# Two of the eight square chunks of a dilated attention head computed with seven block products instead of eight

## The diff under test

- The head's order: group 3 first, by four plain entries, then groups 1 and 2 together as squares of 256 rows by 1024 columns, eight of them, two by the scheme of the up blocks. A head has 14 ring entries instead of 12. VectorE adds weights for two of them and combines the products; ScalarE copies v, which GpSimd did.
- The attention of the head before goes into the banks that the extra products use later, at entries 2, 3, 5, 6 instead of 2, 4, 6, 8. The norm's factor is applied to the squares, v and the factors of q and k instead of when PSUM is read.
- The start: loads of x and of weights are spaced by waits, x is transposed later, some matmuls on zeros are added, a mask comes in by a matmul instead of an addition by GpSimd.
- Seams: one split of the feed-forward's h moves ahead into the last up block, `mix_h` and the weight sums change places in the down pass, and the last square finishes one 128 x 512 part after another, with an addition and a store for each.

`ENTRIES` is std 0, 1, 2, 3, one 4, std 5, sum 4, one 6, sum 6, std 7. The core of the diff:

```diff
-A_HEAD, B_HEAD, OUT, UP, UP_BLOCKS, DOWN = 8, 12, 16, len(ENTRIES), FB // 4, len(DOWN_ENTRIES)
+B_ENTRIES = tuple(("all", j) for j in range(4)) + ENTRIES
+B_ONES = [e for e, (what, j) in enumerate(B_ENTRIES) if what == "one"]
+B_SUMS = [e for e, (what, j) in enumerate(B_ENTRIES) if what == "sum"]
...
+    if B0 <= c < BO0:
+        return B_ENTRIES[(c - B0) % B_HEAD][0]
...
+SPLIT_AT = [None] * 3 + [5] + [BLOCK_LAST[b - 2] + 4 for b in range(4, H_BLOCKS)]
...
-B_STEPS = (2, 4, 6, 8)
+B_STEPS = (2, 3, 5, 6)
...
-WARM = 20
+WARM, KEEP_WARM = 20, 8
...
-        def b_bank(g, odd):
-
-            return 4 + 2 * ((g + odd) % 2)
+        def b_bank(odd):
+
+            return 4 * (1 - odd)
...
+                        if j > 1:
+                            sp.wait_ge(w_in[j - 2], 16 * loads_of(c + j - 2))
                         load_x(j)
+                        if j > 1:
+                            sp.wait_ge(x_in[j - 1], 16)
                     free_slot(c + j, more)
...
+            def load_b_head(c, h):
+                pieces = ((0, HD, 0), (HD, HD, 1024), (256, VD, 2048))
+                for e, (what, j) in enumerate(B_ENTRIES):
+                    if what == "sum":
+                        continue
+                    slot = (c + e) % SLOTS
+                    free_slot(c + e)
+                    tall = 512 if what == "all" else 256
+                    rows = b_w_qkv[0, tall * j:tall * (j + 1), :].rearrange("(k p) c -> p k c", p=P)
+                    for at, n, first in pieces:
+                        if what == "all":
+                            cols = rows[:, :, 4096 * 2 + first:4096 * 2 + first + H * n][:, :, bass.ts(h, n)]
+                            sp.dma_start(tiles_of(w_raw, slot)[:, :, at:at + n], cols).then_inc(w_in[slot], 16)
+                        else:
+                            for g, tiles in enumerate((slice(1, 3), slice(0, 4, 3))):
+                                cols = rows[:, :, 4096 * g + first:4096 * g + first + H * n][:, :, bass.ts(h, n)]
+                                sp.dma_start(tiles_of(w_raw, slot)[:, tiles, at:at + n], cols).then_inc(w_in[slot], 16)
...
+            pool.wait_ge(x_in[1], 16)
...
-                pool.wait_ge(b_raw_act, 3 * h + 3)
-                pool.wait_ge(b_raw_dve, 3 * h + 3)
-                if h > 0:
-                    pool.wait_ge(b_pv, h)
-                nc.gpsimd.tensor_copy(b_v, b_raw[:, :, 256:512]).then_inc(b_vheld, 1)
...
+                if last:
+                    chunk_used(act, c + 6)
+                    split_h(layer, 2)
...
+            def b_take(c, h, odd, turn):
+                chunk_used(act, c, turn * B_TURN)
                 at_least(act, b_tqk, h)
                 at_least(act, b_vheld, h)
-                if is_turn(h, 0) and g == 0:
-                    act.wait_ge(r_rstd, 3)
-                nc.scalar.activation(b_raw[:, 2 * g, :], psum[:, b_bank(g, odd), :], ACT.Copy,
-                                     scale=r_r[:, 0:1]).then_inc(b_raw_act, 1)
+                nc.scalar.activation(b_raw[:, 4, :], psum[:, b_bank(odd), :], ACT.Copy).then_inc(b_raw_act, 1)
+
+            def b_take_p1(c, h, odd, turn):
+                chunk_used(act, c, turn * B_TURN)
+                nc.scalar.activation(b_raw[:, 0, :], psum[:, b_bank(1 - odd), :], ACT.Copy).then_inc(b_p1_out, 1)
 
             def b_squares(h):
-                act.wait_ge(b_raw_act, 3 * h + 3)
-                act.wait_ge(b_raw_dve, 3 * h + 3)
-                nc.scalar.activation(b_sq, b_raw[:, :, 0:256], ACT.Square).then_inc(b_sq_ready, 1)
-
-            def b_attend(j, h, steps):
+
+                act.wait_ge(b_raw_act, h + 1)
+                act.wait_ge(b_raw_dve, h + 1)
+                act.wait_ge(r_rstd, 3)
+                raw, sq, held = (t.rearrange("p (g m) c -> p g m c", m=M) for t in (b_raw, b_sq, b_v))
+                for m in range(M):
+                    act.wait_ge(b_summed, 4 * h + 2 * m + 2)
+                    nc.scalar.activation(sq[:, :, m, :], raw[:, :, m, 0:256], ACT.Square,
+                                         scale=r_r[:, m:m + 1]).then_inc(b_sq_ready, 1)
+                at_least(act, b_pv, h)
+                for m in range(M):
+                    ins = nc.scalar.activation(held[:, :, m, :], raw[:, :, m, 256:512], ACT.Copy, scale=r_r[:, m:m + 1])
+                ins.then_inc(b_vheld, 1)
...
+            def b_add_weights(c, to, turn):
+
+                dve.wait_ge(w_in[c % SLOTS], landed(c) + turn * b_turn_loads(c))
+                dve.wait_ge(lo_ready, lows(to - SLOTS) + turn * B_TURN)
+                sum_tiles(c, to)
...
+            def sum_tiles(c, to):
+
+                b, t = tiles_of(w_raw, c % SLOTS), tiles_of(w_raw, to % SLOTS)
                 chain.step(nc.vector.tensor_tensor(t[:, 0:2, :], b[:, 1::2, :], b[:, 0:1, :].to_broadcast([P, 2, 512]),
...
                         if DOWN_LAST_ONE[p] + 6 == e:
                             down_combine(layer, p)
                     if c + e < END:
                         split_up(c + e, 0)
-                    for b in range(2, H_BLOCKS):
-                        if BLOCK_LAST[b - 2] + 4 == e:
+                    if e + 1 in DOWN_FAST:
+                        add_weights(c + e + 1, c + e + 3, 0)
+                        mix_h(layer, DOWN_FAST.index(e + 1))
+                    for b in range(3, H_BLOCKS):
+                        if SPLIT_AT[b] == e:
                             split_h(layer, b)
                     for f, one in enumerate(DOWN_FAST):
-                        if one - 2 == e:
-                            mix_h(layer, f)
...
+            def add_last():
+
+                for i in range(2 * M):
+                    q, m = 2 + i // M, i % M
+                    r = resid[:, m, 512 * q:512 * (q + 1)]
+                    dve.wait_ge(last_part, i + 1)
+                    nc.vector.tensor_tensor(r, psum[:, down_bank(1, 1) + i, :], r, ALU.add).then_inc(out_ready, 1)
...
+            def b_combine(c, h, odd, turn):
+
+                u = b_raw[:, 0:4, :]
+                p1, p6, p7, p5 = (psum[:, b_bank(1 - odd) + i, :] for i in range(4))
+                at_least(dve, b_tqk, h)
+                at_least(dve, b_vheld, h)
+                dve.wait_ge(b_p1_out, h + 1)
+                chunk_used(dve, c, turn * B_TURN)
+                chain.step(nc.vector.tensor_tensor(u[:, 1, :], p6, u[:, 0, :], ALU.add))
+                chain.settle()
+                chain.step(nc.vector.tensor_tensor(u[:, 2, :], p5, u[:, 1, :], ALU.subtract))
+                chain.settle()
+                nc.vector.tensor_tensor(u[:, 1, :], p7, u[:, 1, :], ALU.add)
+                nc.vector.tensor_tensor(u[:, 3, :], u[:, 2, :], p7, ALU.subtract).then_inc(b_combined, 1)
+
+            def b_sum(c, h, odd, turn):
+
+                chunk_used(dve, c, turn * B_TURN)
+                dve.wait_ge(b_combined, h + 1)
+                for m in range(M):
+                    for g in range(2):
+                        i = 2 * g + m
+                        nc.vector.tensor_tensor(b_raw[:, i, :], psum[:, b_bank(odd) + i, :], b_raw[:, i, :],
+                                                ALU.add).then_inc(b_summed, 1)
...
+                chain.settle()
+                r = n_r.rearrange("p (g m s) -> p g m s", m=M, s=2)
+                chain.step(nc.vector.tensor_tensor(
+                    r, r, r_r.unsqueeze(1).unsqueeze(3).to_broadcast([P, G, M, 2]), ALU.mult))
...
+                    if e + LEAD + 1 == B_ONES[0]:
+                        b_add_weights(c + B_ONES[0], c + B_SUMS[0], turn)
+                    if e + LEAD + 2 == B_ONES[1]:
+                        b_add_weights(c + B_ONES[1], c + B_SUMS[1], turn)
...
+                    if e == 3:
+                        b_take(c + e, h, odd, turn)
+                    if e == B_HEAD - 2:
+                        b_combine(c + B_SUMS[-1], h, odd, turn)
+                    if e == B_HEAD - 1:
+                        b_sum(c + e, h, odd, turn)
...
+            def last_square(c, x, own):
+
+                for half, tiles in enumerate(((1, 2), (0, 3))):
+                    for m in range(M):
+                        for i, tile in enumerate(tiles):
+                            ins = product(x[i], m, c, tile, psum[:, own + 2 * half + m, :], False, i == 1)
+                        ins.then_inc(last_part, 1)
...
+                    if layer == 1 and e == DOWN - 1:
+                        last_square(c + e, x, own)
...
+            def b_entry_of(c, e, h, odd, turn):
+
+                what, j = B_ENTRIES[e]
+                own, other = b_bank(odd), b_bank(1 - odd)
+                if what == "all":
+                    moving(c, turn * B_TURN, range(4 * j, 4 * j + 4), 512, [(own, own + 1)], j == 0, j == 3)
+                    return
+                pe.wait_ge(lo_ready, lows(c) + turn * B_TURN)
+                x = [xT[:, 2 * j + i, :, :] for i in range(2)]
+                if what == "std":
+                    def taken():
```

(121 more changed lines are left out.)

207 lines of the change are left out of this document (104 added, 103 removed).

## The computation

```python
def dilated_attention(h, w_qkv, q_gain, k_gain, w_o, rel_bias):
    qkv = (h @ w_qkv).reshape(B, S, N_SW_GROUPS, SW_GROUP_COLS)
    for g, (window, dil) in enumerate(SW_GROUPS):
        q, k, v = jnp.split(qkv[:, :, g], [nqk, 2 * nqk], axis=-1)
        q = rmsnorm(q, q_gain[g]); k = rmsnorm(k, k_gain[g])
            ...
    o = alpha[0] * outs[0] + alpha[1] * outs[1] + alpha[2] * outs[2]
    return o @ w_o

def reference(...):
    for i in range(DEPTH):
        y = rmsnorm(h, ln_mix[i])
        h = h + (diff_attention(y, ...) if i % 2 == 0 else dilated_attention(y, ...))
        h = h + conv_ffn(rmsnorm(h, ln_ffn[i]), ...)
```

## Where the time went without the edit

| what | value |
|---|---|
| median time | 2549.54 us |
| profiled execution, its own time | 2548.21 us |
| its span | 2546.4 us |
| TensorE matmul busy | 2528.2 us (99%) |
| VectorE busy | 1909.3 us (75%) |
| ScalarE busy | 1363.5 us (54%) |
| mean busy share of the DMA queue that loads the weights | 56.1% |
| granted TensorE clock, mean | 0.998 |
| TensorE busy in 845 to 945 us (first layer, up to down) | 97.05 of 100 us |

### Profiler output for the unedited kernel

How to read it: one execution, slowest core, us unless ns; L and a number is a source line. 1 busy time by engine, 2 the same in 40 slices (tenths; PEclk the granted TensorE clock), 3 DMA queues, 4 the chain that set the end, 5 groups by cost and what they waited for, 6 DMA issues and landing times.

```text
span 2546.4 us, 33477 instructions
## 1 busy us (share of the span) xinstructions
PE 2528.2 (99%) x11967; PEld 2119.1 (83%) x11967; DVE 1909.3 (75%) x2139; ACT 1363.5 (54%) x1481; POOL 47.2 (2%) x46
## 2 busy tenths in 40 slices
PE   9999999999999999999999999999999999999999
PEld 7889888888888878888888888888888888887887
DVE  5566667898888988985656555556688888898897
ACT  5545555666666555555444344434566666555554
POOL 2000000000000000000000000000000000000000
PEclk9999999999999999999999999999999999999999
DMA  8555554646464556566555565553464645555654
GB/s 271 169 163 172 174 198 147 217 166 230 149 230 164 196 184 215 190 211 188 175 175 164 170 183 172 175 185 136 156 237 149 229 167 201 195 170 200 215 169 155
DMA packets 359034, 471.83 MB, mean 185 GB/s; under 512 B 15808, under 2 KB 212624, under 8 KB 358816
## 3 DMA queue, kind: packets, MB, share of 16 engines
q1 hardware_dynamic: 357248, 465.63, 56.1%
q0 software_dynamic: 1456, 4.89, 0.6%
q10 hardware_dynamic: 240, 0.10, 0.0%
HBM read 468.44 MB, written 3.68 MB: 185 GB/s over the span
## 4 chain that ended last, share of the span: by engine, by line
PE 91%; DVE 5%; ACT 2%; issue 1%; DMA 1%; SPq 0%; DVEq 0%; ACTq 0%
PE psum L1762 16%; PE psum L1764 16%; PE psum L1763 16%; PE psum L1654 12%; PE psum L1656 12%; PE psum L1655 12%; DVE w_lo L1041 2%; PE psum L1809 1%; ACT w_hi L635 1%; PE psum L1925 1%; DVE xT L1368 1%; DMA w_raw<-in_f_w_down 1%; PE psum L1611 1%; DVE phase L1314 0%; DVE phase L1320 0%
## 5 line engine op out<-in xcount | busy, mean ns | idle before, releaser
L635 ACT ACTIVATE w_hi<-w_raw 128x2048 fp32r<-128x2048 f32 (+1 forms) x328 | 599.8, 1831 | 417.2 <-PE psum L1764 317.9
L1041 DVE TENSOR_TENSOR w_lo<-w_raw,w_hi 128x2048 fp32r<-128x2048 f32 (+1 forms) x328 | 708.1, 2179 | 136.6 <-ACT w_hi L635 136.3
L1762 PE MATMUL psum<-w_hi,xT 128*128 128x512 f32 x1782 | 698.5, 392 | 7.3 <-DVE xT L1368 6.4
L1764 PE MATMUL psum<-w_hi,xT 128*128 128x512 f32 x1782 | 695.0, 390 | 0.0
L1763 PE MATMUL psum<-w_lo,xT 128*128 128x512 f32 x1782 | 694.7, 390 | 0.0
L1654 PE MATMUL psum<-w_hi,xT 128*128 128x512 f32 (+1 forms) x1520 | 573.1, 377 | 0.0
L1656 PE MATMUL psum<-w_hi,xT 128*128 128x512 f32 (+1 forms) x1520 | 565.1, 372 | 0.0
L1655 PE MATMUL psum<-w_lo,xT 128*128 128x512 f32 (+1 forms) x1520 | 564.4, 371 | 0.0
L1031 DVE TENSOR_TENSOR w_lo<-w_raw,w_hi 128x2048 fp32r<-128x2048 f32 (+1 forms) x192 | 402.0, 2111 | 170.8 <-ACT w_hi L624 170.2
L1762 PEld LDWEIGHTS psum<-w_hi,xT 128*128 128x128 f32 x1782 | 335.3, 188 | 81.5 <-DVE xT L1368 12.4
L1764 PEld LDWEIGHTS psum<-w_hi,xT 128*128 128x128 f32 x1782 | 335.3, 188 | 70.3
(11 more groups left out here) (188 smaller groups left out, 1770.7 us busy)
## 6 DMA issues: line engine op xcount, KB each, us to landing
w_raw<-in_f_w_up SPq DMA_DIRECT2D x352, 512.0 KB, 4.8
w_raw<-in_f_w_down SPq DMA_DIRECT2D x176, 512.0 KB, 5.1
w_raw<-in_a_w_qkv SPq DMA_DIRECT2D x96, 512.0 KB, 4.5
w_raw<-in_b_w_qkv SPq DMA_DIRECT2D x192, 256.0 KB, 3.5
w_raw<-in_b_w_qkv SPq DMA_DIRECT2D x96, 512.0 KB, 5.5
w_raw<-in_a_w_o SPq DMA_DIRECT2D x16, 1024.0 KB, 5.2
w_raw<-in_b_w_o SPq DMA_DIRECT2D x16, 1024.0 KB, 5.3
resid<-in_x SPq DMA_DIRECT2D x4, 512.0 KB, 10.8
```

The source lines that it names most:

```text
L635: nc.scalar.activation(w_hi[:, slot, cols], w_raw[:, slot, cols], ACT.Copy).then_inc(hi_ready, 1)
L1041: nc.vector.tensor_tensor(w_lo[:, slot, cols], w_raw[:, slot, cols], w_hi[:, slot, cols], ALU.subtract).then_inc(lo_ready, 1)
L1762: pe.matmul(o, xh, hi, start=start, stop=False)
L1764: return pe.matmul(o, xl, hi, start=False, stop=stop)
```

## Forecast, written ahead of the run

TensorE was taken to bound the dilated heads, so only fewer matmuls or less idle time help: 10.9 + 3 + 1 + 1.5 - 1 = 15.4 us saved, giving 2534 us, range 2527 to 2542.

## On the chip

New time over old: 1.0094, so slower.

The changed kernel takes 2575.89 us (median of 4 runs, 2574.11 to 2577.21) against 2549.78 us of the kernel before in the same comparison: a ratio of 1.0094, 95% interval 1.0079 to 1.0109. It is about 26 us slower. The profiled execution took 2574.11 us, with a span of 2572.3 us.

A forecast was written before the change was run, and what follows sets the result against it.

The forecast's parts named there:

- six matmuls fewer a head return 1.36 us: Dilated heads: TensorE does 282 matmuls instead of 288, saving 1.36 us a head, 10.9 us in eight heads.
- VectorE's additions stay hidden: Dilated heads: up-block density leaves room for 22 us of VectorE additions a head; the added ones are fewer.
- The attention's steps are closer together: Dilated heads: scores come one entry after the transposes instead of two; 1 us in all is allowed for waits.
- The strongest way to the other side: Head ends: TensorE waits 2.5 us a head, closer steps cost 0.5 more; 2557 us. Chance of slower: 0.03.
- The seams return 3 us: Up-to-down seams of both layers: the earlier split of h and new down-pass order return some 3 us of idle.
- the start 1: Kernel start: of 4.84 us of idle TensorE time, spaced loads may return 1 us.
- the end 1.5: After TensorE's last work, 4.48 us remain; storing the last square in parts should save 1.5 us.

The follow-up runs named there:

- the waits cut to 3.42 us: The changed kernel with only ScalarE's copy of the third group put ahead of the attention's step, VectorE's left behind its softmax part: 2571.84 us, ratio 1.0076.
- Waits of 0.85 us: The changed kernel with the attention's pieces at entries 2, 4, 6, 7 instead of 2, 3, 5, 6, copies unmoved: 2536.78 us, ratio 0.9945.

## Review

### Why the prediction was wrong

The main cause of the slowdown is the order of work in the queues of ScalarE and VectorE. The change puts the attention's softmax step at entry 3, the entry after which the products of the head's third group are copied out of their two PSUM banks. Both copies stand behind the softmax in their queues, and TensorE needs the banks half an entry later, where the kernel before left four entries. It stands idle seven times for 4.64 us, 32.5 us, which makes it some 35.5 us late, and it then works at half clock (a granted clock of 0.50) for a few microseconds each time, 11.5 us more. With nothing but the two copies put ahead of the softmax the kernel took 2528.8 us instead of 2575.9.

Point by point:

- TensorE bounds the dilated heads, and six matmuls fewer a head return 1.36 us, 10.9 us in all. The term was right, once the waits were gone. With the copies put first a head took 72.26 us against 73.61 before, 1.35 us less, and dilated attention with its projection 682.3 us against 693.0, 10.8 us less.
- VectorE's additions stay hidden. Right. VectorE works 52.6 us in a head of 72.26 us, 11 more than before, and with the copies first TensorE is busy for all of the head.
- The attention's steps are closer together, with three small copies to do in between, and 1 us in all is allowed for waits. This is the step that failed. It looked at whether each piece of attention has time before the next one, and that was so. It did not look at what else stands at the same entry in the same queue. In the second head's trace the softmax takes from 1221.9 to 1228.7 us; what the copies behind it read was ready at 1219.9, and TensorE wanted the banks at 1224.6. The waits were 32.5 us instead of 1. With the attention's pieces at entries 2, 4, 6, 7 and the copies left alone, the kernel took 2536.8 us, so it was the new place of the softmax that made the two meet.
- The half clock behind a wait was not in the sum at all. With the waits filled with matmuls whose result nobody reads, the clock stayed at 1.00 and the kernel took 2564.4 us, 11.5 us less than the changed kernel.
- The strongest way to the other side was to be a wait of 2.5 us at each head's end, and 0.5 us for the closer steps. The place was wrong: there is no wait at the head's end. The cost was all in the closer steps, 6.5 us a head in seven heads.
- The seams return 3 us, the start 1, the end 1.5. The directions were right, the sizes were off, and at the seams the way was another. By marks in the traces of the kernel before and of the one with the copies first, the stretch up to the end of the first output projection gave 3.8 us (416.64 less 412.84), the two feed-forwards 2.0 and 2.2 us without the end, and the end 1.0 us (4.48 us after the last matmul became 3.5). In the first 25 us the idle time fell from 4.84 to 1.42 us. Part of the start is clock: from 12 to 25 us the granted clock was 0.87 before and 1.00 after. Which of the changes at the start did it is not shown. At the seams the prediction counted on idle time. But that was mostly moved: the one wait of a down pass (2.95 us in the first layer, 3.44 in the second) became five of 0.6 us further down the pass, 3.0 us. The seam's clock of 0.98 became 1.00, and that leaves the clock as the larger part of the gain. So the seam term of 3 us came near the measured 4.2 in part by luck. This is read from the profiles, and no run took the seams alone.

With the copies first the kernel took 2528.8 us, 5 us under the 2534 forecast and inside the range. By the two spans it gained 19.8 us where the sum had 15.4: the start gave 2.8 us more than forecast, the seams 1.2 more, the end 0.5 less, and of the 1 us allowed for waits almost nothing was used.

### What to carry to other kernels

When a step moves in a software pipeline, or when banks are to be used again sooner, list for each engine everything that its queue holds at the new place. Put first what another engine is already waiting for or will need soonest, and put work that itself has to wait, like a softmax between two engines, behind it. Spare time of an engine says nothing here: ScalarE was idle for 5.5 us while the copy in its queue was ready. A wait of TensorE of several microseconds is to be priced with the half clock behind it, here about 1.6 us on top of a wait listed as 4.6 us, and shortening a wait does not have to shorten that part.

### What the runs showed of the hardware

- Each of the seven waits of 4.64 us was followed by 5 to 10 matmuls 0.427 us apart instead of 0.227, at a granted clock of 0.50. With the waits cut to 3.42 us it was 11 or 12 of them in six heads, and 7 in the one where they came only after five matmuls at full speed. In the kernel before, the wait of 2.95 us in the first down pass was also followed by matmuls 0.43 us apart (921.5 to 924.9 us, at a mean granted clock of 0.55). Waits of 0.85 us were not followed by any.
- 20 matmuls whose result nobody reads, put into a wait, made a head faster, 77.3 us against 78.8, since they kept the clock up.
- A wait that the profile lists as 4.64 us of idle time made the next matmul 4.8 us late, as the list counts from the end of the last matmul and not from where the next would have started.
